# A hybrid decoder layer: in-projections in three rounded passes, merge gates in the same stream, the gated state-space output in DRAM

**Trace summary.** The page is one execution under the profiler, slowest core; times in us unless marked ns, Lnnn a source line. Parts: engine busy times, 40 slices in busy tenths (PEclk is TensorE's granted clock), DMA queues, the critical chain, the costliest instruction groups (busy, mean ns, idle before and its releaser), DMA issues.

```text
span 2881.8 us, 34273 instructions
## 1 busy us (share of the span) xinstructions
PE 2587.6 (90%) x11876; PEld 1890.9 (66%) x11876; DVE 1508.3 (52%) x2374; ACT 1051.6 (36%) x1338; POOL 425.4 (15%) x261
## 2 busy tenths in 40 slices
PE   7999999999999976899999999999939999999970
PEld 2376666666666654677789998884427777777750
DVE  3332576766765767200012222115567888888869
ACT  0212645536446454200000000000017777777751
POOL 0000000000000001111034431110002233233220
PEclk8989999999999988899999999999959999999985
DMA  7721222222222211111111113121148999999963
GB/s 269 255 69 41 79 59 61 66 70 66 66 57 79 59 39 37 46 44 36 44 35 47 44 51 110 37 61 52 52 151 290 345 347 347 353 354 342 341 234 134
DMA packets 251191, 379.58 MB, mean 132 GB/s; under 512 B 17395, under 2 KB 167547, under 8 KB 251049
## 3 DMA queue, kind: packets, MB, share of 16 engines
q1 hardware_dynamic: 230272, 336.17, 35.3%
q0 software_dynamic: 11904, 26.15, 2.4%
q10 hardware_dynamic: 8928, 16.26, 1.8%
HBM read 356.21 MB, written 39.76 MB: 137 GB/s over the span
## 4 chain that ended last, share of the span: by engine, by line
PE 39%; issue 7%; DVE 6%; ACT 4%; DMA 2%; POOL 1%; DVEq 0%; ACTq 0%; POOLq 0%; SPq 0%
PE bank L1999 11%; PE bank L1961 5%; PE bank L1963 5%; PE bank L1962 5%; PE bank L2071 4%; ACT we_parts L1080 3%; PE bank L2135 2%; PE bank L2138 2%; PE bank L2139 2%; DVE we_parts L1574 1%; DMA rows_dram<-arena 1%; PE bank L2104 1%; DVE x_parts L1684 1%; ACT arena L1101 1%; PE bank L2145 1%
## 5 line engine op out<-in xcount | busy, mean ns | idle before, releaser
L1835 PE MATMUL bank<-u_whole,arena 128*128 128x344 f32 x2304 | 695.3, 458 | 0.0
L1835 PEld LDWEIGHTS bank<-u_whole,arena 128*128 128x128 f32 x2304 | 437.6, 193 | 221.6 <-issue 16.7
L1961 PE MATMUL bank<-u_parts,w_parts 128*128 128x344 f32 x960 | 313.8, 327 | 14.4 <-DVE u_parts L1434 7.3
L1574 DVE TENSOR_TENSOR we_parts<-u_whole,we_parts 128x2048 fp32r<-128x2048 f32 x129 | 295.1, 2287 | 57.5 <-ACT we_parts L1080 57.5
L1962 PE MATMUL bank<-u_parts,w_parts 128*128 128x344 f32 x960 | 308.6, 321 | 0.0
L1963 PE MATMUL bank<-u_parts,w_parts 128*128 128x344 f32 x960 | 308.5, 321 | 0.0
L1999 PE MATMUL bank<-arena 128*128 128x344 f32 x1056 | 307.8, 452 | 0.0
L1999 PEld LDWEIGHTS bank<-arena 128*128 128x128 f32 x1056 | 200.1, 190 | 101.8
L1080 ACT ACTIVATE we_parts<-u_whole 128x2048 fp32r<-128x2048 f32 x129 | 247.0, 1916 | 51.5 <-PE bank L2135 26.9
L2117 PE MATMUL bank<-we_parts,x_parts 128*128 128x512 f32 x512 | 210.0, 410 | 3.3 <-DVE we_parts L1574 1.9
L2119 PE MATMUL bank<-we_parts,x_parts 128*128 128x512 f32 x512 | 201.4, 393 | 0.0
(11 more groups left out here) (327 smaller groups left out, 3921.1 us busy)
## 6 DMA issues: line engine op xcount, KB each, us to landing
u_whole<-in_w_moe_dram SPq DMA_DIRECT2D x128, 1024.0 KB, 7.4
arena<-in_w_moe_dram SPq DMA_DIRECT2D x64, 1024.0 KB, 7.6
arena<-in_w_ada_dram SPq DMA_DIRECT2D x12, 2048.0 KB, 10.1
arena<-in_w_in_dram SPq DMA_DIRECT2D x48, 512.0 KB, 3.9
w_whole<-in_w_in_dram SPq DMA_DIRECT2D x40, 512.0 KB, 3.8
arena<-cum_dram ACTq DMA_DIRECT2D x62, 256.0 KB, 3.1
arena<-in_state_ssm_dram SPq DMA_DIRECT2D x16, 512.0 KB, 5.5
out_dram<-arena SPq DMA_DIRECT2D x16, 512.0 KB, 4.0
```

The lines of the kernel that those rows point to most:

```text
L1574: dve.tensor_tensor(w_los[v], wraw[slot], w_his[v].bitcast(F32), ALU.subtract).then_inc(wlo_ready, 1)
L1835: last = pe.matmul(banks[part][:, 0:SUB], wslot[u][:, k, :], uT[:, k, part * SUB:(part + 1) * SUB], start=(k == 0), stop=(k == KD - 1))
L1961: pe.matmul(out, w_hi[v][:, k, :], u_hi[:, k, at], start=(k == 0), stop=False)
```

**Old kernel.**

| what | us |
|---|---|
| median of 3 runs | 2881.74 |
| lowest and highest | 2880.91, 2882.03 |
| the profiled execution, its own time | 2883.5 |
| its span, first to last instruction | 2881.8 |
| start of the in-projections to the first `scores(0)` | 163.3 to 270.6 |
| seven turns, `scores(0)` to `scores(0)` | 270.6 to 1078.0 |
| group 7's scan and the first merge tile | 1078.0 to 1195.9 |
| seven merge tiles | 1195.9 to 1469.5 |

**Computes.**

```python
proj = u @ w_in
s_b, s_c, s_h, z, xbc, dt_raw, gate_a, gate_b = jnp.split(proj, _split_points(IN_SIZES), axis=-1)
y_a = (s_b * conv_a) @ w_sc_out
xbc_c = jax.nn.silu(causal_dwconv(xbc) + conv_ssm_b)      # then x, B, C of the state-space scan
yg = y * jax.nn.silu(z)                                    # per group: normed, times ssm_norm_g
y_b = yg @ w_ssm_out
merged = sigmoid(gate_a) * y_a + sigmoid(gate_b) * y_b
x = layernorm(ALPHA * x + (1 + g1) * (merged @ w_o))
```

**Modification.** All 48 units of the groups are made with `projection`, three passes of rounded parts. `u_hi` and `u_lo` are made before the first unit. For each unit, ACT writes the high part of the weight (`high`, after its copy of parts 0, 2, 5, 8, 11 and 14) and POOL subtracts it from the weight (`low`); three pairs of buffers rotate. PE and SP wait for `unit_split` where they waited for the landing and for `proj_done`. The 8 gates of `w_ssm_out`'s merge become units 48 to 55 of the same stream: six in turn 8, beside group 7's scan, and two in a turn 9. Their sigmoid is taken in place, in `merged`.

DVE's `apply` writes into a buffer for one group (`yst`), which POOL sends to `yb_dram` at the end of each turn. After the stream the 16 tiles are loaded back in three DMAs, and `out_tile` makes the 8 product tiles, all 16 slices of each; DVE multiplies them into the gates. `first_product`, `first_tile` and the merge of gate b go. Buffers move: `merged` from `u_whole` into the arena, the rows of the next stage into `u_whole`. The first expert's weights are loaded after the last `u2_ready` instead of the last `wo_done`. What follows is the core of the diff.

```diff
-        merged_f = u_whole[:, :]
...
+        merged_f = arena[:, S0:V2]
...
+            def load_out(h, half):
+
+                sp.dma_start(wslot[(2, 1, 5, 4)[2 * (h % 2) + half]], w_ssm_v[:, KD * (1 - half):KD * (2 - half),
+                                                                         h * P:(h + 1) * P]).then_inc(
+                    w_landed[(2, 1, 5, 4)[2 * (h % 2) + half]], 16)
...
+                for u in units:
+                    if isinstance(g, int) and g == GROUPS and u == 3:
+                        pass
+                    else:
+                        sp.wait_ge(unit_split, g * 6 + (u + 1))
+                    if not (isinstance(g, int) and g >= GROUPS - 1):
+                        load_unit(u, group_cols(g + 1)[u])
+                    elif g == GROUPS - 1 or u < 2:
+                        load_unit(u, COL_GB + (6 * (g - GROUPS + 1) + u) * P)
+                    elif u != 3:
+                        load_out((u - 2) // 2, (0, 1, 1, 0)[u - 2])
...
+            turn(GROUPS - 1, True)
+            turn(GROUPS, True)
+
+            sp.wait_ge(unit_split, 56)
+            load_out(0, 1)
+            sp.wait_ge(normed, 72)
+            sp.wait_ge(hs_stored, 256)
+            sp.wait_ge(pstate_stored, 128)
+            yb_v = yb_dram.rearrange("k p t -> p k t")
+            sp.wait_ge(stage_stored, 32 + 7 * 16)
+            sp.dma_start(yb[1][:, 0:6, :], yb_v[:, KD:KD + 6, :]).then_inc(yb_landed[1], 16)
+            sp.wait_ge(stage_stored, 32 + 8 * 16)
+            sp.dma_start(yb[1][:, 6:KD, :], yb_v[:, KD + 6:2 * KD, :]).then_inc(yb_landed[1], 16)
+            sp.wait_ge(proj_done, 168)
+            sp.dma_start(yb[0], yb_v[:, 0:KD, :]).then_inc(yb_landed[0], 16)
+            for h in range(2, KD):
+                sp.wait_ge(yb_done, 3 * h - 3)
+                for half in range(2):
+                    load_out(h, half)
...
             sp.wait_ge(wo_done, TILES + 1)
+            sp.wait_ge(u2_ready, TILES + 1)
...
+            def low(g, u):
+
+                pool.wait_ge(unit_high, g * 6 + (u + 1))
+                pool.tensor_tensor(pair_lo[u % 3], wslot[u], pair_hi[u % 3].bitcast(F32),
+                                   ALU.subtract).then_inc(unit_split, 1)
+
+            def diag_turn(g, x):
+
+                if x:
+                    pool.wait_ge(sbc_ready, g * 2 + 1)
+                else:
+                    pool.wait_ge(silu_done, g * 4 + 4)
+                pool.tensor_tensor(diag, widen(ident, 1, NS), widen(proc[2 + x][:, SEQ:TOK], 2, N),
+                                   ALU.mult).then_inc(diag_ready, 1)
+
+            def turn(g):
+
+                low(g, 2)
+                diag_turn(g - 1, 0)
+                low(g, 3)
+                diag_turn(g - 1, 1)
+                for u in (4, 5):
+                    low(g, u)
+                for u in range(2):
+                    low(g + 1, u)
+                pool.wait_ge(pstate_stored, g * 16)
+                pool.wait_ge(normed, g * 9)
+                pool.dma_start(yb_dram[ds(g * 2 - 2, 2), :, :].rearrange("j p t -> p j t"), yst).then_inc(stage_stored, 16)
+
+            for m in range(8):
+                low(m // 6, m % 6)
             pool.wait_ge(mod_stored, 16)
...
                 ut(i)
 
+            act.wait_ge(mod_done, 12)
+            act.wait_ge(ut_ready, TILES)
+            act.wait_ge(ut_s_ready, 1)
+            for k in range(0, KD, 2):
+                act.activation(u_hi[:, k:k + 2, :], uT[:, k:k + 2, :], ACT.Copy).then_inc(u_hi_ready, 1)
+
+            def high(g, u):
+
+                act.wait_ge(w_landed[u], g * 16 + 16)
+                act.activation(pair_hi[u % 3], wslot[u], ACT.Copy).then_inc(unit_high, 1)
+
+            for i, n in enumerate((48, 32, 32, 32)):
+                act.wait_ge(x0_stored[i], n)
+            act.wait_ge(x_turned, TILES + 1)
+            for u in range(2):
+                high(0, u)
+
...
+                            act.wait_ge(y_gated, 72)
+                        dst = merged_f[:, (6 + u) * TOK:(7 + u) * TOK] if gates_last else raw[u]
+                        act.activation(dst[:, (s % 3) * SUB:(s % 3 + 1) * SUB], banks[s % 3][:, 0:SUB],
                                        ACT.Copy).then_inc(raw_ready, 1)
+                        if not gates_last and s in (0, 2, 5, 8, 11, 14):
+                            u = (2, 3, 4, 5, 0, 1)[(s + 1) // 3]
+                            high(g + 1 if u < 2 else g, u)
...
+                    if s == 6:
+                        act.wait_ge(stage_stored, gp * 16 + 32)
...
+                act.wait_ge(raw_ready, 147 + 3 * h)
+                at = slice(h * TOK, (h + 1) * TOK)
+                act.activation(merged_f[:, at], merged_f[:, at], ACT.Sigmoid).then_inc(gsig_ready, 1)
...
             st.settle()
             dve.wait_ge(dt_raw, 1)
+            for k in range(0, KD, 2):
+                dve.wait_ge(u_hi_ready, k // 2 + 1)
+                dve.tensor_tensor(u_lo[:, k:k + 2, :], uT[:, k:k + 2, :], u_hi[:, k:k + 2, :].bitcast(F32),
+                                  ALU.subtract).then_inc(u_lo_ready, 1)
...
                                                         ybuf[c % 2][:, j, 0:w], normg[:, ds(g * 2 + j, 1)],
...
-                merge_b(i + 1)
+            for h in range(KD):
+                dve.wait_ge(gsig_ready, h + 1)
+                for part in range(3):
+                    dve.wait_ge(yb_done, 3 * h + part + 1)
+                    m = merged_f[:, h * TOK + part * SUB:h * TOK + (part + 1) * SUB]
+                    dve.tensor_tensor(m, m, banks[(0 if h % 2 else 3) + part][:, 0:SUB], ALU.mult).then_inc(merged_b, 1)
...
+            def projection(out, hi, lo, part):
+
+                at = slice(part * SUB, (part + 1) * SUB)
+                for k in range(KD):
+                    pe.matmul(out, hi[:, k, :], u_hi[:, k, at], start=(k == 0), stop=False)
+                    pe.matmul(out, hi[:, k, :], u_lo[:, k, at], start=False, stop=False)
+                    last = pe.matmul(out, lo[:, k, :], u_hi[:, k, at], start=False, stop=(k == KD - 1))
+                return last
...
                 def sub(s):
                     u, part = s // 3, s % 3
                     if part == 0:
-                        pe.wait_ge(w_landed[u], g * 16 + 16)
-                    if ssd or s >= 3:
+                        pe.wait_ge(unit_split, g * 6 + (u + 1))
+                    if not (isinstance(g, int) and g == 0 and s < 3):
                         pe.wait_ge(raw_ready, g * 18 + (s - 2))
-                    for k in range(KD):
-                        last = pe.matmul(banks[part][:, 0:SUB], wslot[u][:, k, :],
-                                         uT[:, k, part * SUB:(part + 1) * SUB], start=(k == 0), stop=(k == KD - 1))
-                    last.then_inc(proj_done, 1)
+                    projection(banks[part][:, 0:SUB], pair_hi[u % 3], pair_lo[u % 3], part).then_inc(proj_done, 1)
 
...
+            def out_tile(h):
+
+                first = 0 if h % 2 else 3
+                for half in range(2):
+                    pe.wait_ge(yb_landed[1 - half], 16 if half else 32)
+                    slot = (2, 1, 5, 4)[2 * (h % 2) + half]
+                    pe.wait_ge(w_landed[slot], (160 if slot == 1 else 144) + 16 * (h // 2 + 1))
+                    for part in range(3):
+                        if half == 0 and h == 1:
+                            pe.wait_ge(raw_ready, 168)
+                        if half == 0 and h > 1:
+                            pe.wait_ge(merged_b, 3 * (h - 2) + part + 1)
+                        for k in range(KD):
+                            last = pe.matmul(banks[first + part][:, 0:SUB], wslot[slot][:, k, :],
+                                             yb[1 - half][:, k, part * SUB:(part + 1) * SUB],
+                                             start=(half == 0 and k == 0), stop=(half == 1 and k == KD - 1))
+                        if half == 1:
+                            last.then_inc(yb_done, 1)
+
+            for h in range(KD):
+                out_tile(h)
 
```

More of the change, by code:

```diff
@@ L511, in load_states, with turn @@
                     sp.dma_start(hs[:, :, j, :], state_rows(t["state_ssm"], g * 2 + j)).then_inc(h0_landed, 16)
-            def turn(g, load, ssd):
+            def turn(g, ssd, units=range(6)):
                 gp = g - 1 if ssd else None
@@ L547, in _ @@
                 load_unit(u, group_cols(0)[u])
+            turn(0, False, range(2))
             sp.wait_ge(cols_copied, 5)
@@ L1949, in _ @@
-            step_sizes()
-            with pe.Fori(0, GROUPS - 1) as i:
-                turn(i + 1, True, True)
-            turn(GROUPS, False, True)
-            pe.wait_ge(normed, 72)
-            pe.wait_ge(raw_ready, 144)
-            def projection(out, v, part):
-                at = slice(part * SUB, (part + 1) * SUB)
-                for k in range(KD):
-                    pe.matmul(out, w_hi[v][:, k, :], u_hi[:, k, at], start=(k == 0), stop=False)
```

(36 more changed lines are left out.)

309 lines of the change are left out of this document (112 added, 197 removed).

**Predicted.** It took DVE's loop, not the nearly full PE, as the turns' floor. Start -9.8, seven turns +20.3 and the end -53.9 us took the profiled 2883.5 to 2840.1, less 1.8 for the median: 2838 us, range 2798 to 2870.

**Outcome.** Faster: a run takes 1.6% less time than it did.

The changed kernel takes 2830.75 us (median of 4 runs, 2827.66 to 2839.50) against 2881.32 us (2874.90 to 2882.03): ratio 0.9835, 95% interval 0.9816 to 0.9855, so 1.65% faster. Forecast were 2838 us and 2798 to 2870. The profiled execution took 2830.51 us with a span of 2828.7 us.

The account below looks back on a forecast made before the run.

Parts of the forecast that it names:

- What bounds the kernel: Middle turns: PE is full, but a loop through DVE is as long; chunks take 7.50 us with or without parts.
- The passes: PE's projections: three rounded passes cost 0.471 us against 0.578 unrounded, so a part goes from 4.63 to 3.77 us.
- Start: Before and in turn 0: +9.1 us waiting for `u_lo`, 18.9 less for 22 shorter parts; sum -9.8 us.
- Turns: Middle turns: -1.9 us from faster parts, +4.6 to +4.9 from POOL's subtractions; net +2.9 each, +20 over seven.
- `low(g, 5)` and `low(g+1, 0)`: POOL's subtractions after parts 8 and 11 hold DVE's next state update: +1.3 us each.
- Parts 14 and 15: Late in a middle turn, where DVE waits 5.18 us for the root: 0.7 us kept of a possible 1.7.
- `low(g, 2)`: POOL's subtraction after part 0's copy, amid DVE's convolutions and on the path: +2.0 us a turn.
- Turn 8, 9 and the product: Eighth `scores(0)` to short convolution: gates fill the last scan; 337.6 us in place of 391.5, so -53.9 us.
- Left at nothing: First expert's weights, asked for about 9 us later, still come 12 us before use: no cost; without cover, up to 3 us.
- POOL harmless: Rival: POOL gets in only where DVE waits, -1.9 us a turn: 2802 us; chance 0.2.
- PE as the bound: Rival: PE sets the turns, -15.5 us each in seven turns: 2708 us; chance 0.03.
- The clock of the silence: Rival: PE's longer wait before `scores(0)` puts a part and a spread at half clock, 2.6 us a turn: 2858 us; chance 0.17.

Follow-up runs that it names:

- e4: Changed kernel with two passes in the stream, the weight's high part by the low part of u left out: turns of 119.3 us, 2818.31 us.
- e1: Changed kernel with the stream's in-projections and merge gates unrounded, no high or low parts of weights: turns of 115.3 us, 2828.07 us.
- e2: Changed kernel with POOL's low part subtracting one of eight slices from group 1 on: turns of 113.6 us, 2800.42 us.
- e6: e5 with POOL also waiting for the last gated chunk before `low(g+1, 0)`: 2809.96 us.
- e11: e6 with the low parts of units 2 to 5 all behind POOL's second diagonal: turns of 114.5 us, 2805.55 us.
- e10: The changed kernel measured once more with nothing altered: 2835.24 us.
- e5: Changed kernel with POOL's `low(g, 2)` moved behind the first diagonal and `low(g, 3)` behind the second: 2817.45 us.
- e13: e12 without the filler matmuls before the first `scores(0)`: turns of 112.5 us, 2792.63 us.
- e7: e6 with the group's output stored by SP in place of POOL: 2810.61 us.
- e12: e11 with 48 extra matmuls, read by nobody, in PE's wait before each `scores(0)`: turns of 112.9 us, 2806.05 us.
- e9: Changed kernel with 56 extra matmuls, read by nobody, in PE's wait before each `scores(0)`: 2852.13 us.

**Why the prediction was right.**

The place of the gain and the bound of the turns were as forecast, and the time came out 7 us (0.3%) under it. That closeness is in part luck, as the turns show. By its steps:

- **What bounds the kernel**: right, and shown three ways. A third of the passes less (e4) does not shorten a turn; parts of 4.63 us for 3.77 (e1) do not lengthen it; less work on POOL (e2) shortens it by 3.6 us.
- **The passes**: 0.157 us each in the trace too, and worth nothing in all as POOL's work lies here (e1); with it nearly gone (e2) or moved (e6, e11) they are worth 28 and 18 to 23 us against e1.
- **Start**: -9.8 forecast. First part to `scores(0)` took 87.8 us for 88.4; the other 3 us are the late dt matmuls, scatter as e10 shows.
- **Turns**: +2.9 forecast, +1.9 measured. The terms, from the turn at 731.88 us against the one at 730.46 before, 117.07 us for 115.62. Up to the first spread multiplication: 0 forecast, -0.2. There `low(g, 3)` stretches 1.6 us, and the scores come 0.56 later at the lower clock, which I had not counted; against it stands the whole 2.43 us wait for the spread, of which I had counted only 0.86. Parts 5 to 7: -1.1, as forecast. `low(g, 5)` and `low(g+1, 0)` were mis-sized: each holds its state update for 1.0 us, but ACT's exponential behind it is then no longer waited for (0.53 to 0.18 us), so 0.6 to 0.7 and not 1.3 each (e6 gives 0.5 for one). Parts 14 and 15: -1.2 for -0.7. `low(g, 2)`: +1.9 for +2.0 (e5: 2.03). Missed altogether was DVE's gap at the turn's end, 5.1 to 5.8 us for 4.0 to 4.15: +1.2 in this turn. The convolutions' waits give back 0.35. Two terms too high and one missing offset each other; the sum was nearer than its terms. `low(g, 4)` at 0 was right in this profile, but it is the one that cost 4.5 us in a turn of e10.
- **Wait before `scores(0)`**: 8.7 forecast, 10.9 to 11.6 measured, since `low(g, 2)` delays the silu and leaves PE idle 2 us longer. In e5, with that low part gone, it is 9.2.
- **Turn 8, 9 and the product**: -53.9 forecast, -55.8 measured; turn 8 and 9 took 112.8 us for 114.5, the tiles 222.2 for 222.1, and the reload did not stall PE at all where 1 us was allowed (no two product matmuls lie more than 0.29 us apart).
- **Left at nothing**: the first expert's weights are asked for at 2047.77 us and first used at 2059.75, so the 12 us of cover are there. Everything behind the tiles is 3.0 us shorter; nothing was tried on that.
- **Rivals**: POOL harmless is out by e2, PE as the bound by e4. The clock of the silence was the one that I under-priced. Before, the first matmul of `scores(0)` took 0.33 us in four of the six turns and DVE had the scores after 0.81 to 0.94 us; now it takes 0.48 in every one and DVE has them after 1.37. That is 0.36 us a turn on average, not the 2.6 of the rival, because DVE no longer waits for the spread behind. e4's 119.3 and e13's gain of 2 us a turn show what it can come to, some 2 us a turn in each direction.

Open: why DVE's gap at the turn's end is 4.1 us on average in the kernel before and 4.2 in e1, the two with unrounded parts (3.7 to 4.5), and 5.2 to 5.6 in all with rounded ones (4.8 to 6.5). POOL's store (e7) and the length of its subtractions (e2: 5.37, as in the changed kernel) are ruled out. The rounded parts have three times as many matmul instructions; e4, with twice as many, has 5.45, so their number alone does not order the gaps, and nothing varied it by itself.

**What to carry to other kernels.**

When an engine looks full, ask who it runs beside: a stage is sped up only by what shortens the loop that closes last, and here filling an idle scan was worth 50 us and cheaper passes nothing, until their helper work was put elsewhere: with unrounded parts 2828 us (e1), with rounded ones 2831 as first placed, 2806 with POOL's work moved (e11) and 2793 with PE's wait filled as well (e13). Helper work on POOL has to be placed, not just hidden: put it where DVE waits or reads PSUM, and let DVE's long SBUF instruction start first. A filler that pays in one order of the helper work costs in another (e12 and e9). Before cutting PE's work beside a latency-bound loop, look at its clock; the small matmuls on the path pay for it.

**What the runs showed of the hardware.**

- A start 0.01 us sooner decides 2.2 us: the later of DVE and POOL waits for the other's whole instruction (e10: 3.42 us for 1.23). One such loss made a second and then had PE's spread at its lower clock (e9): 6 us from a shift of 0.6.
- Filler matmuls read by nobody are worth 1.6 us a turn where PE would be silent for 9 us (e11 to e12) and cost their own 7.2 where it would not.
- With the third pass left out the granted clock averaged 0.72 and 0.73 in three stretches of a turn's chunks (e4; 736 to 742, 754 to 760 and 778 to 784 us), where the changed kernel has 1.00 in all the chunks looked at: between the two levels of 1.2 and 2.4 GHz, PE was at the lower one for about half of each.
